# Expert weights of a routed layer loaded with several adjacent rows a partition

**Trace summary.** The page is one execution under the profiler, slowest core; times in us unless marked ns, Lnnn a source line. Parts: engine busy times, 40 slices in busy tenths (PEclk is TensorE's granted clock), DMA queues, the critical chain, the costliest instruction groups (busy, mean ns, idle before and its releaser), DMA issues.

```text
span 1259.0 us, 31631 instructions
## 1 busy us (share of the span) xinstructions
PE 986.8 (78%) x13385; PEld 605.3 (48%) x13386; DVE 157.1 (12%) x356; ACT 166.8 (13%) x433; POOL 97.6 (8%) x311
## 2 busy tenths in 40 slices
PE   3249999987979686855777789997779968689964
PEld 1147787744645353433444445554445544345532
DVE  0001401244101010100000001110101100011102
ACT  2011512031101010100010101110101110101101
POOL 0000000001111010100010101110101110101100
PEclk9569999985989898988898989998989998999988
DMA  8933558578999999999999997999999999999997
GB/s 317 364 144 134 218 224 351 208 289 350 407 408 409 410 409 410 410 409 409 410 410 409 410 410 306 411 409 410 410 409 410 410 410 409 410 410 410 409 410 290
DMA packets 120334, 461.46 MB, mean 367 GB/s; under 512 B 4141, under 2 KB 6998, under 8 KB 120054
## 3 DMA queue, kind: packets, MB, share of 16 engines
q1 hardware_dynamic: 114784, 456.14, 91.4%
q10 hardware_dynamic: 5526, 4.97, 1.3%
HBM read 458.48 MB, written 2.62 MB: 366 GB/s over the span
## 4 chain that ended last, share of the span: by engine, by line
SPq 52%; PE 27%; DMA 11%; ACTq 4%; issue 3%; DVE 1%; ACT 1%; POOL 0%; POOLq 0%; DVEq 0%
SPq L332 26%; SPq L340 16%; DMA weight_slots<-w_mlp 10%; PE banks L1297 9%; PE banks L1078 7%; SPq L338 6%; PE banks L1197 2%; PE banks L1209 2%; ACTq L484 2%; DMA weight_slots<-parked 2%; SPq L311 1%; PE banks L1041 1%; PE banks L1117 1%; SPq L370 1%; PE banks L1290 1%
## 5 line engine op out<-in xcount | busy, mean ns | idle before, releaser
L1297 PE MATMUL banks<-weight_slots,work_sb 128*32 128x256 f32 x9408 | 580.4, 399 | 33.7 <-ACT work_sb L697 27.4
L1297 PEld LDWEIGHTS banks<-weight_slots,work_sb 128*32 128x32 f32 x9408 | 323.2, 116 | 267.1 <-issue 43.6
L1290 PE MATMUL banks<-b1q,bsel 128*32 128x256 f32 x784 | 70.4, 433 | 152.5 <-DMA weight_slots<-w_mlp 145.4
L1078 PE MATMUL banks<-weight_slots 128*128 128x256 f32 x400 | 90.0, 387 | 38.0 <-DVE weight_slots L760 38.0
L1290 PEld LDWEIGHTS banks<-b1q,bsel 128*32 128x32 f32 x784 | 22.4, 115 | 182.7 <-DMA weight_slots<-w_mlp 105.0
L1078 PEld LDWEIGHTS banks<-weight_slots 128*128 128x128 f32 x400 | 77.2, 194 | 50.6 <-issue 40.0
L451 POOL TENSOR_TENSOR gsel<-sel,gates 128x128 f32<-128x128 f32 x98 | 37.0, 399 | 769.5 <-PE banks L1324 769.2
L985 DVE TENSOR_SCALAR work_sb<-banks 128x256 f32<-128x256 f32 x49 | 20.8, 424 | 570.6 <-PE banks L1297 570.6
L689 ACT ACTIVATE work_sb<-work_sb 128x256 f32<-128x256 f32 x49 | 20.4, 416 | 329.9 <-DVE work_sb L985 329.9
L678 ACT COPY work_sb<-banks 128x256 f32<-128x256 f32 x50 | 18.6, 372 | 314.5 <-PE banks L1283 314.5
L1276 PE MATMUL banks<-work_sb,gm 32*128 32x256 f32 x800 | 57.3, 400 | 0.6 <-ACT work_sb L700 0.6
(11 more groups left out here) (189 smaller groups left out, 467.5 us busy)
## 6 DMA issues: line engine op xcount, KB each, us to landing
weight_slots<-w_mlp SPq DMA_DIRECT2D x64, 4096.0 KB, 27.9
weight_slots<-w_mlp SPq DMA_DIRECT2D x64, 2048.0 KB, 29.0
weight_slots<-w_mod SPq DMA_DIRECT2D x4, 4096.0 KB, 17.3
weight_slots<-w_mod SPq DMA_DIRECT2D x4, 2048.0 KB, 18.9
weight_slots<-w_in SPq DMA_DIRECT2D x2, 4096.0 KB, 23.8
weight_slots<-w_in SPq DMA_DIRECT2D x2, 2048.0 KB, 32.5
weight_slots<-w_out SPq DMA_DIRECT2D x1, 4096.0 KB, 20.9
weight_slots<-w_in SPq DMA_DIRECT2D x1, 3072.0 KB, 16.9
```

What stands on the lines that cost most here:

```text
L1078: last = mm(b[:, 0:SEQ], w[:, k, cols], hT[:, k, :], start=(k == 0), stop=(k == KT - 1))
L1290: mm(bank[part[q], :], bsel[:, bias_row + q // 2, :], b1q[:, (q % 2) * QW:(q % 2 + 1) * QW], start=True, stop=False)
L1297: last = mm(bank[part[q], :], turned[:, at:at + BLK], w[:, k, cols[q]], start=(bias_row is None and k == 0), stop=(k == KT - 1))
```

**Starting point.**

| what | value |
|---|---|
| median of 3 runs | 1262.68 us (1261.89 to 1262.98) |
| profiled execution: span | 1259.0 us |
| TensorE matmul busy | 986.8 us, 78% of the span |
| DVE, ACT, POOL busy | 12%, 13%, 8% |
| moved by DMA | 461.46 MB in 120334 packets, mean 367 GB/s |
| HBM read | 458.48 MB |

**Computes.**

```python
def moe_ffn(h, w_router, b_router, w1, b1, w2, b2):      # h: (1, 256, 1024), all fp32
    ...                                                  # top 4 of 32 experts for each token
    def expert_block(args):
        xb, e = args
        hb = xb @ w1[e] + b1[e]                          # w1[e]: 1024 x 2048
        g, lin = hb[:, :D_EXPERT], hb[:, D_EXPERT:]
        g = jnp.minimum(g, SWIGLU_LIMIT)
        lin = jnp.clip(lin, -SWIGLU_LIMIT, SWIGLU_LIMIT)
        act = g * jax.nn.sigmoid(SWIGLU_ALPHA * g) * (lin + 1.0)
        return act @ w2[e] + b2[e]                       # w2[e]: 1024 x 1024
    ...                                                  # weighted sum of the experts' rows
```

**Change tried.** Partition p now holds the adjacent rows 8p to 8p+7 of w_mlp1. The first slot of an expert takes rows 8p to 8p+3 with all 2048 columns, the second slot rows 8p+4 to 8p+7, each as one run of 32 KB a partition. In w_mlp2 a partition holds pairs of adjacent rows, runs of 8 KB. The order of the contraction changes with it: the gather reads column pairs of `h2` that lie 32 bytes apart, and the transposes read every second column. Each w_mlp1 slot is now used by both the gate and the linear half, so TensorE does half of the gate sum, half of the linear sum (a new semaphore `lower_read` then frees the first slot), then the other halves around the gather. The number of matmuls and the bytes moved stay.

```diff
--- before.py
+++ after.py
@@ -38,6 +38,7 @@
 MAX_BLOCKS = SEQ // BLK
 HALF = 512
 NQ, QW = 4, D // 4
+PAIR = 2
 QUARTER = 32
 ALPHA, LIMIT, EPS = 1.702, 7.0, 1e-6
 SLOTS, PIECE = 6, KT * D
@@ -261,6 +262,7 @@
         gather_full, xturn_full, gm_full, g_full, l_full, aturn_full, res_full, combined = map(
             sem, ("gather_full", "xturn_full", "gm_full", "g_full", "l_full", "aturn_full",
                   "res_full", "combined"))
+        lower_read = sem("lower_read")
         reloaded, fsq_ready, normed, first_out_ready, out_ready, out_done = map(sem, (
             "reloaded", "fsq_ready", "normed", "first_out_ready", "out_ready", "out_done"))
 
@@ -271,8 +273,18 @@
         w_mod, w_in = piece(t["w_mod"][0]), piece(t["w_in"][0])
         w_br_attn, w_br_sg = piece(t["w_br_attn"][0]), piece(t["w_br_sg"][0])
         w_out = piece(t["w_out"][0])
-        w1 = t["w_mlp1"].rearrange("l e (k p) n -> (l e) p k n", p=P)
-        w2 = t["w_mlp2"].rearrange("l e (k p) n -> (l e) p k n", p=P)
+        w1 = t["w_mlp1"].rearrange("l e (p k) n -> (l e) p (k n)", k=KT)
+        w2 = t["w_mlp2"].rearrange("l e (q p j) n -> (l e) p q (j n)", p=P, j=PAIR)
+
+        def w1_half(s):
+            return W[:, s].rearrange("p k n -> p (k n)").rearrange("p (k n) -> p k n", n=2 * D)
+
+        def w1_dest(s):
+            return W[:, s].rearrange("p k n -> p (k n)")
+
+        def w2_dest(s, rows_half):
+            return W[:, s, rows_half].rearrange("p k n -> p (k n)").rearrange("p (q n) -> p q n", q=2)
+
         x_dram = t["x"].rearrange("b (t p) n -> p (b t) n", p=P)
         out_dram = out.rearrange("b (t p) n -> p (b t) n", p=P)
         IN_W = t["w_in"].shape[2]
@@ -325,30 +337,36 @@
                 else:
                     sp.dma_start(W[:, s], w_out).then_inc(slot_full[s], 16)
 
+            def load_w1(e, s, upper):
+
+                sp.dma_start(w1_dest(s), w1[e, :, upper * PIECE:(upper + 1) * PIECE]
+                             ).then_inc(slot_full[s], 16)
+
             def load_w2(e, half):
 
-                for rows_half, done in ((slice(0, 4), slot_full[3 * half + 2]),
-                                        (slice(4, 8), w2_rest_full[half])):
-                    sp.dma_start(W[:, 3 * half + 2, rows_half], w2[e, :, rows_half]).then_inc(done, 16)
+                for rows_half, pairs, done in (
+                        (slice(0, 4), slice(0, 2), slot_full[3 * half + 2]),
+                        (slice(4, 8), slice(2, 4), w2_rest_full[half])):
+                    sp.dma_start(w2_dest(3 * half + 2, rows_half), w2[e, :, pairs]).then_inc(done, 16)
 
             def load(e, half, value):
 
                 s = 3 * half
-                sp.wait_ge(g_full, value)
-                sp.dma_start(W[:, s], w1[e, :, :, 0:D]).then_inc(slot_full[s], 16)
+                sp.wait_ge(lower_read, value)
+                load_w1(e, s, 0)
                 sp.wait_ge(l_full, value)
-                sp.dma_start(W[:, s + 1], w1[e, :, :, D:2 * D]).then_inc(slot_full[s + 1], 16)
+                load_w1(e, s + 1, 1)
                 sp.wait_ge(res_full, value)
                 load_w2(e, half)
 
 
             sp.wait_ge(*piece_done[FRONT_PIECES - 3])
-            sp.dma_start(W[:, 0], w1[0, :, :, 0:D]).then_inc(slot_full[0], 16)
+            load_w1(0, 0, 0)
             sp.wait_ge(*piece_done[FRONT_PIECES - 2])
-            sp.dma_start(W[:, 1], w1[0, :, :, D:2 * D]).then_inc(slot_full[1], 16)
+            load_w1(0, 1, 1)
 
             sp.wait_ge(merged_ready, KT)
-            sp.dma_start(W[:, 3], w1[1, :, :, 0:D]).then_inc(slot_full[3], 16)
+            load_w1(1, 3, 0)
             sp.wait_ge(*piece_done[FRONT_PIECES - 1])
             load_w2(0, 0)
 
@@ -358,7 +376,7 @@
             sp.dma_start(park[:, TT * D:(TT + 1) * D], rows[:, 3, :]).then_inc(parked, 16)
             sp.wait_ge(parked, 32)
             sp.wait_ge(front_done, 1)
-            sp.dma_start(W[:, 4], w1[1, :, :, D:2 * D]).then_inc(slot_full[4], 16)
+            load_w1(1, 4, 1)
             load_w2(1, 1)
             sp.wait_ge(order_ready, 1)
             used = sp.alloc_register("blocks_used")
@@ -374,7 +392,7 @@
 
             n = sp.value_load(nblk[0:1, EXPERTS - 2:EXPERTS - 1], min_val=1, max_val=MAX_BLOCKS)
             sp.reg_add(used, used, n)
-            sp.wait_ge(g_full, sp.snap(used))
+            sp.wait_ge(lower_read, sp.snap(used))
             sp.dma_start(W[:, 0, 0:TT + 1, :].rearrange("p k n -> p (k n)"),
                          park).then_inc(reloaded, 16)
             sp.wait_ge(first_out_ready, 1)
@@ -1253,8 +1271,8 @@
             open_sums((0, 1))
 
 
-            for done in (xturn_full, gm_full, g_full, l_full, aturn_full, res_full, combined,
-                         gather_full):
+            for done in (xturn_full, gm_full, g_full, lower_read, l_full, aturn_full, res_full,
+                         combined, gather_full):
                 pe.sem_inc(done, 1)
             pe.wait_ge(table_ready, 1)
             blk = pe.alloc_register("pe_block")
@@ -1265,7 +1283,9 @@
             def gather():
                 for m in range(TT):
                     for q in range(NQ):
-                        last = mm(bank_x[part[q], :], sel[:, m, :], h2[:, m, cols[q]],
+                        last = mm(bank_x[part[q], :], sel[:, m, :],
+                                  h2[:, m, :].rearrange("t (n k) -> t n k", k=KT)
+                                  [:, :, PAIR * q:PAIR * (q + 1)],
                                   start=(m == 0), stop=(m == TT - 1))
                 last.then_inc(gather_full, 1)
 
@@ -1280,23 +1300,26 @@
             def turn(bank, rows_sb, full):
 
                 for j in range(2):
-                    last = tr(bank[:, j * P:(j + 1) * P], rows_sb[:, j * P:(j + 1) * P], ident[:])
+                    last = tr(bank[:, j * P:(j + 1) * P],
+                              rows_sb.rearrange("p (n j) -> p j n", j=PAIR)[:, j, :], ident[:])
                 last.then_inc(full, 1)
 
-            def layer(bank, w, turned, bias_row, full, rest=None):
-
-                if bias_row is not None:
-                    for q in range(NQ):
-                        mm(bank[part[q], :], bsel[:, bias_row + q // 2, :],
-                           b1q[:, (q % 2) * QW:(q % 2 + 1) * QW], start=True, stop=False)
-                for k in range(KT):
-                    if k == 4 and rest is not None:
-                        pe.wait_ge(*rest)
+            def add_bias(bank, bias_row):
+
+                for q in range(NQ):
+                    mm(bank[part[q], :], bsel[:, bias_row + q // 2, :],
+                       b1q[:, (q % 2) * QW:(q % 2 + 1) * QW], start=True, stop=False)
+
+            def half_layer(bank, w, first_col, turned, upper, begins, done):
+
+                for k in range(4 * upper, 4 * upper + 4):
                     at = (k % 2) * P + (k // 2) * BLK
                     for q in range(NQ):
-                        last = mm(bank[part[q], :], turned[:, at:at + BLK], w[:, k, cols[q]],
-                                  start=(bias_row is None and k == 0), stop=(k == KT - 1))
-                last.then_inc(full, 1)
+                        c = first_col + q * QW
+                        last = mm(bank[part[q], :], turned[:, at:at + BLK], w[:, k % 4, c:c + QW],
+                                  start=(begins and k == 0), stop=(k == KT - 1))
+                if done is not None:
+                    last.then_inc(done, 1)
 
             def expert_block(base, full, full_rest):
 
@@ -1307,13 +1330,18 @@
                 pe.wait_ge(bsel_ready, this)
                 pe.wait_ge(xgT_ready, this)
                 pe.wait_ge(slot_full[base], full)
-                layer(bank_g, W[:, base], xgT, 0, g_full)
+                lower, upper = w1_half(base), w1_half(base + 1)
+                add_bias(bank_g, 0)
+                half_layer(bank_g, lower, 0, xgT, 0, False, None)
+                pe.wait_ge(actT_ready, prev)
+                add_bias(bank_l, 2)
+                half_layer(bank_l, lower, D, xgT, 0, False, lower_read)
+                pe.wait_ge(slot_full[base + 1], full)
+                half_layer(bank_g, upper, 0, xgT, 1, False, g_full)
 
                 pe.wait_ge(sel_ready, following)
                 gather()
-                pe.wait_ge(actT_ready, prev)
-                pe.wait_ge(slot_full[base + 1], full)
-                layer(bank_l, W[:, base + 1], xgT, 2, l_full)
+                half_layer(bank_l, upper, D, xgT, 1, False, l_full)
                 pe.wait_ge(res_ready, prev)
                 combine(False)
                 pe.wait_ge(xg_evac, following)
@@ -1329,8 +1357,9 @@
                 pe.wait_ge(actT_ready, this)
                 pe.wait_ge(xgT_ready, following)
                 pe.wait_ge(slot_full[base + 2], full)
-                layer(bank_y, W[:, base + 2], actT, None, res_full,
-                      (w2_rest_full[base // 3], full_rest))
```

(3 more changed lines are left out.)

**Estimate beforehand.** The prediction took full DMA engines to bound the expert stage, some 921 us going by the weights' rate. From 1262.7 us it took 37 for longer packets and added 2 for TensorE: about 1228 us, between 1210 and 1254.

**Outcome.** The kernel now needs 3.2% less time.

| | before | after |
|---|---|---|
| median | 1262.29 us (4 runs) | 1221.86 us (1221.71 to 1223.45, 4 runs) |
| ratio | | 0.9684, 95% interval 0.967 to 0.9698 |
| span of the profiled execution | 1259.0 us | 1220.1 us |
| DMA packets | 120334 | 46607 |
| mean rate over the span | 367 GB/s | 378 GB/s |

What follows compares the result with a forecast made beforehand.

Steps and rivals of the forecast that it cites:

- What bounds the kernel: Expert stage, about 315 to 1244 us: the DMA engines are full, share 1.03 and 410 GB/s, and set the pace.
- The rate's gain, 4% of 921 us: Full DMA stretch of the expert stage: longer packets save 4 to 5% for w_mlp1, 2 to 3% for w_mlp2, together 37 us.
- The evidence for it: End of the kernel before: 12 KB runs at 421 GB/s for a full share against 398 for 4 KB, 5% less time a byte.
- The 2 us given back: Dense stretch where TensorE falls behind: a faster stream runs into TensorE sooner, which costs 2 us of the gain.
- The new order and the gather: Expert stage: half sums add no matmul; a gather at twice 53.2 us hides behind DMA, save some 3 us, not counted.
- the release of the first slot: Expert stage: the new order of half sums frees the first w_mlp1 slot under 1 us later.
- The way to the other side: Expert stage: 16 engines meet in HBM, rate falls 3% to 398 GB/s, ending near 1290 us; chance of slower 0.13.
- The ceiling that the Trainium skill gives: DMA rate of the expert stage: at most 435 GB/s; 921 us at that rate would save an estimated 53 us.

**Why the prediction was right, and what each of its terms measured.**

The main cause: the DMA engines are full through the expert stage, and every packet, here one contiguous piece of HBM, costs them a fixed time beside its bytes. With the same bytes in 73727 fewer packets (46607, not 120334) the rate rose from 410 to 429 GB/s, and over the some 921 us that went by this rate that is 921 x (1 - 410/429) = 40.8 us; 40.4 us were measured between the medians and 38.9 us between the two profiled executions. That it is the number of packets, and not the place of the rows or TensorE's new order, was shown by keeping both and cutting the w_mlp1 runs to 4 KB again: 410 GB/s and 1265.57 us, against 1231.71 us with the same placement in 32 KB runs (both with w_mlp2 in 4 KB runs). With 8 and 16 KB runs the kernel took 1245.86 and 1236.87 us, in the order of the packets. Whether the fixed time is spent on the packet itself or on the jump from one contiguous piece to the next isn't shown: no run changed one without the other. The size of the fixed part is worked out from the two rates, 410 GB/s with 4 KB runs and 429 GB/s with two thirds of the bytes in 32 KB and a third in 8 KB runs: a time per byte and a time per packet that give both put packets of no cost at 435.7 GB/s. On 16 engines 410 GB/s is 159.8 ns for 4096 bytes and 435.7 GB/s is 150.4 ns, so a packet costs about 9.4 ns beside its bytes. These constants gave the full rates of four kernels with other mixes of runs within 2 GB/s.

**What bounds the kernel: right.** The prediction said that the DMA engines set the pace from 315 to 1244 us. Their share went from 1.03 to 1.01 with the change, which is still full, while the rate rose, and the time followed the rate.

**The rate's gain, 4% of 921 us: right in kind, a little small.** It gave w_mlp1 4 to 5% of its own transfer time and w_mlp2 2 to 3%, in all 37 us. With w_mlp1 alone changed the kernel gained 30.2 us, which is 4.9% of two thirds of 921 us; with w_mlp2 alone 8.5 us, 2.8% of the last third. Both lie at the upper end of their bands, and the sum took 4% (37 us) where 4.4% (40.8 us) came. That is 3.8 of the 6 us between the predicted 1228 and the measured 1221.86.

**The evidence for it was weaker than its use.** The prediction took the gain from the end of the kernel before, where runs of 12 KB follow the weights: rate divided by share gave 421 GB/s (and 415) for them, over stretches of 3 (and 2) us, and 398 for the 4 KB runs. A full share isn't one number: it was 1.03 with 4 KB runs and 1.01 after the change at full load. Divided by it the gain looks like 398 to 425 GB/s, 6.7%, where the rate itself rose by 4.6%. The fitted time per byte and per packet puts 12 KB runs at 3.9% less time a byte than 4 KB runs, not at 5%. The 5% was then used for 32 KB runs, nearly three times as long, for which the same fit gives 5.1%. That the two errors cancelled was luck.

**The 2 us given back because a faster stream runs into TensorE sooner: right in size, by luck.** Between 740 and 800 us, where TensorE falls behind, 7.9 us of transfer were lost before and 10.3 us after. But with TensorE's new order and 4 KB runs, at the old full rate of 410 GB/s, 10.4 us were lost, and with the old order and only w_mlp2 in 8 KB runs, at 414 GB/s, 8.6 us. So what came is mainly the cost of the new order and its gather, which the prediction named as some 3 us and left out of the sum; that a faster stream adds to it isn't shown.

**The new order and the gather cost little: right, but not nothing.** With the new order, two transfers a slot and 4 KB runs throughout, the kernel was 3.7 us slower than before: about 2.5 us of it in the stretch where TensorE is behind and 1.3 us between 280 and 315 us, where the expert stage starts. The prediction allowed the gather's matmuls to take twice their time; they took 397 ns each in that kernel and 417 ns in the kernel after, instead of 384, which is 3.3 and 6.5 us more in all. By how much the order of the half sums, the gather, the transposes that read every second column and the second transfer share in the 3.7 us was not separated. The prediction put the release of the first slot under 1 us later, and the code has one bias sum more ahead of it, whose matmuls take 0.61 us in the kernel after at 857.26 us.

**The way to the other side did not come.** The prediction feared that engines that each read one long run a fixed distance apart would meet in HBM and fall to 398 GB/s. No stretch of the full stage shows it, with any length of run from 4 to 32 KB. The ceiling that the Trainium skill gives, 435 GB/s ("DMA: Bandwidth & Descriptors", "Where 436 GB/s comes from"), agrees with these runs: their rates, extended to packets of no cost, meet at 435.7 GB/s, an estimate of the fit above, and the highest of a full stretch of 160 us is 429.

**One thing in the profile misleads.** In the kernel before, more than half of the chain of waits was SyncE held at issuing loads. With w_mlp1 in 8 KB runs SyncE was held just as long, 93% of the time in a stretch of the expert stage as before, and the kernel was 16.0 us faster; with the new order in 4 KB runs the hold was a smaller part of the chain (47%, not 52%) and the kernel 3.7 us slower. The held issue is how a full queue looks from the issuing engine.

**What to carry to other kernels.**

Where the DMA engines are full and the runs are already 4 KB, there can still be some per cent in longer runs, here 3.2% of the time: choose which rows share a partition so that a transfer is one contiguous piece a partition, and let the contraction's order follow, since a sum over k doesn't mind it. Count the packets before and after, and price them by two measured rates rather than by the share: w_mlp1 in 8 KB runs has half as many packets and in 16 KB runs a quarter, and they gained 16.0 and 25.0 of the 30.2 us that 32 KB runs gained, so most of the gain doesn't need the longest run. Then look at the stretches where another engine is behind, as nothing is gained there: here the new order lost 2.4 us in such a stretch.

**What the runs showed of the hardware.**

A packet from HBM costs about 9.4 ns of its engine beside its bytes, an estimate from the rates of 410 and 429 GB/s; as one cost for all lengths from 4 to 32 KB it gives the other rates within 2 GB/s. Where one packet is one contiguous piece of HBM, as in all of these kernels, the cost can lie with either. The busy share of full engines falls as packets grow (1.03, 1.02, 1.01, 1.01 with w_mlp1 in runs of 4, 8, 16 and 32 KB and w_mlp2 in 4 KB), so it can't be used as a fixed measure of a full queue across run lengths. Matmuls of the gather that read column pairs 32 bytes apart took 392 ns each and adjacent columns 379 ns, both at a granted clock of 1.00 (740 to 800 us of the kernels after and before). A w_mlp1 load took longer from issue to landing in the faster kernel, 36.4 us and not 27.9, and the kernel is faster all the same; more bytes standing in the queue ahead of a load, as its issue is held less, is a reading that no run tested.
